# A written table of rooms for the raw weight chunks, and three GpSimd passes moved to later blocks

**Trace summary.** How to read it: one execution, slowest core, us unless ns; L and a number is a source line. 1 busy time by engine, 2 the same in 40 slices (tenths; PEclk the granted TensorE clock), 3 DMA queues, 4 the chain that set the end, 5 groups by cost and what they waited for, 6 DMA issues and landing times.

```text
span 1276.4 us, 15286 instructions; the slowest of 8 cores (1264.9 to 1276.4 us)
## 1 busy us (share of the span) xinstructions
PE 1116.1 (87%) x5424; PEld 849.0 (67%) x5424; DVE 999.8 (78%) x1367; ACT 680.7 (53%) x882; POOL 73.8 (6%) x66
## 2 busy tenths in 40 slices
PE   4676898999999999999899999995798988888784
PEld 1222587888888888888777788754566655555453
DVE  4787656887878888885879856588899999787776
ACT  3776544343443534333555443464687877676763
POOL 0323300000000000000034000001000000000000
PEclk9889799999999999999999999897898999898997
DMA  8999655877687776863246677788899999999992
GB/s 280 309 322 335 212 178 194 249 231 258 226 279 243 251 261 231 278 212 104 65 151 192 196 273 222 276 282 296 289 330 335 326 332 334 329 327 335 335 328 82
DMA packets 87195, 328.32 MB, mean 257 GB/s; under 512 B 9936, under 2 KB 10576, under 8 KB 83024
## 3 DMA queue, kind: packets, MB, share of 16 engines
q1 hardware_dynamic: 84528, 320.53, 76.8%
q10 hardware_dynamic: 2592, 6.82, 1.6%
HBM read 326.78 MB, written 0.52 MB: 256 GB/s over the span
## 4 chain that ended last, share of the span: by engine, by line
PE 32%; DVE 29%; DMA 23%; issue 7%; ACT 5%; DVEq 2%; POOL 1%; ACTq 0%; SPq 0%; POOLq 0%
DVE w L1384 16%; PE acc L759 13%; DMA rawb<-wstream 9%; PE sc L903 6%; DMA raw<-wstream 6%; DMA adab<-wada_late 4%; DVE adab L1714 4%; ACT w L1062 4%; PE acc L964 3%; DMA xst<-xc 2%; PE acc L921 2%; PE qb L779 1%; DVE g L1568 1%; PE tb L744 1%; PE sc L850 1%
## 5 line engine op out<-in xcount | busy, mean ns | idle before, releaser
L759 PE MATMUL acc<-x,w 128*128 128x512 f32 (+1 forms) x1920 | 370.9, 351 | 2.0 <-DVE w L1384 2.0
L1384 DVE TENSOR_TENSOR w<-rawb,w 128x1024 fp32r<-128x1024 f32 x264 | 315.2, 1243 | 49.2 <-ACT w L1062 48.1
L759 PEld LDWEIGHTS acc<-x,w 128*128 128x128 f32 x1920 | 308.6, 189 | 49.7 <-issue 2.3
L1062 ACT ACTIVATE w<-rawb 128x1024 fp32r<-128x1024 f32 x264 | 267.0, 1051 | 56.2 <-DMA rawb<-wstream 37.7
L1062 ACT ACTIVATE w<-raw 128x1024 fp32r<-128x1024 f32 (+1 forms) x142 | 147.9, 1048 | 165.3 <-DMA raw<-wstream 95.8
L1384 DVE TENSOR_TENSOR w<-raw,w 128x1024 fp32r<-128x1024 f32 (+1 forms) x142 | 171.2, 1215 | 75.4 <-ACT w L1062 74.6
L964 PE MATMUL acc<-w,fhl 128*128 128x512 f32 x512 | 148.1, 436 | 25.9 <-DVE w L1384 22.0
L1714 DVE CUSTOM_DVE_ANT_0 adab<-adab,silrow 128x1024 f32<-128x1024 f32 x128 | 156.0, 1220 | 14.3 <-DMA adab<-wada_late 13.4
L1026 PE MATMUL sc<-w,uhl 128*128 128x512 f32 x512 | 148.5, 431 | 19.3 <-DVE w L1384 10.5
L964 PEld LDWEIGHTS acc<-w,fhl 128*128 128x128 f32 x512 | 100.1, 207 | 66.1 <-ACT w L1062 28.5
L1026 PEld LDWEIGHTS sc<-w,uhl 128*128 128x128 f32 x512 | 97.8, 205 | 69.3 <-issue 37.0
(11 more groups left out here) (228 smaller groups left out, 1104.0 us busy)
## 6 DMA issues: line engine op xcount, KB each, us to landing
rawb<-wstream SPq DMA_DIRECT2D x270, 512.0 KB, 18.5
adab<-wada_late SPq DMA_DIRECT2D x128, 512.0 KB, 4.7
raw<-wstream SPq DMA_DIRECT2D x97, 512.0 KB, 5.1
adar<-wada_early SPq DMA_DIRECT2D x32, 1024.0 KB, 10.3
raw<-wown SPq DMA_DIRECT2D x41, 512.0 KB, 5.2
xst<-xc ACTq DMA_DIRECT2D x16, 384.0 KB, 9.6
raw<-wsmall SPq DMA_DIRECT2D x4, 384.0 KB, 15.4
adar<-wsmall SPq DMA_DIRECT2D x4, 384.0 KB, 9.2
```

Source lines behind the costliest of these rows:

```text
L759: ins = pe.matmul(bank[:, lo:hi], w2[slot_of(n)][:, w, kk * P:(kk + 1) * P], token_tiles(CK * j + kk, x)[:, lo // P:hi // P, :, :], start= ...
L1062: act.activation(whi(slot)[:, 0:width(n)], buf[:, 0:width(n)], ACT.Copy).then_inc(S["hi_ready"], 1)
L1384: tt(wlo(slot)[:, 0:w], raw_of(n)[0][:, 0:w], w2[slot].bitcast(f32)[:, 0, 0:w], ALU.subtract).then_inc(S["lo_ready"], 1)
```

**Starting point.**

- time, median of 3 runs: 1281.12 us (1280.07 to 1355.87)
- time of the profiled execution: 1278.17 us
- its span, slowest core (core 4): 1276.4 us (the cores: 1264.9 to 1276.4)
- TensorE busy (matmul): 1116.1 us, 87%
- VectorE busy: 999.8 us, 78%
- ScalarE busy: 680.7 us, 53%
- GpSimd busy: 73.8 us, 6%
- moved by DMA: 328.32 MB, mean 257 GB/s
- chain that ended last: TensorE 32%, VectorE 29%, DMA 23%
- loads of the ring (`rawb<-wstream`): 270, 512 KB each, 18.5 us from issue to landing

**Reference program.**

```python
def finish_layer(h, mixed, gt1, sh2, sc2, gt2, w_out, ln1_g, ln1_b, w_ff1, w_ff2, ln2_g, ln2_b):
    y = mixed @ w_out
    h = layer_norm(ALPHA * h + gt1 * y, ln1_g, ln1_b)
    u = modulate(h, sh2, sc2)
    ff = jnp.square(jax.nn.relu(u @ w_ff1)) @ w_ff2
    return layer_norm(ALPHA * h + gt2 * ff, ln2_g, ln2_b)
```

**Patch.** The ring of 29 buffers is replaced by a table of 41 rooms, worked out once in Python: the 29, and 12 more places in memory that is idle for a while (`map0` to `map2`, `own0` to `own2`, `ybuf0`, `ybuf1`, `mix0`, `mix1`, `gate`, `xo`). Six of them, the maps and the own places, are used once; the others go round with the rest, and `ybuf0` and `ybuf1` also once before. Each feed-forward chunk behind the first five takes the room that is freed first, and waits for its last holder alone. GpSimd's three skip passes wait for the start of the blocks 11, 12 and 13, one each. The constants are `AHEAD_BASES` = 27 and `RAW_A` = 2.

```diff
--- before.py
+++ after.py
@@ -103,6 +103,7 @@
 OUT_CHUNKS = 2 * KT
 FF0 = OUT0 + OUT_CHUNKS
 BLOCKS = DFF // 512
+SKIP_BLOCK = 11
 FF1_CHUNKS = FF2_CHUNKS = 8
 N_CHUNKS = FF0 + BLOCKS * (FF1_CHUNKS + FF2_CHUNKS)
 
@@ -173,6 +174,11 @@
     return FF0 + FF1_CHUNKS + 16 * b + FF1_CHUNKS + i if b < BLOCKS - 1 else N_CHUNKS - FF2_CHUNKS + i
 
 
+BASES = 29
+AHEAD_BASES = BASES - RAW_A
+ONE_SHOT_OUT = 3
+ONE_SHOT_FF = 3
+ROW_ENDS = 9
 WHOLE_CHUNKS = {OUT0 + c for c in WHOLE}
 SPLIT_LATE = [n for n in range(OUT0, N_CHUNKS) if n not in WHOLE_CHUNKS]
 
@@ -180,6 +186,34 @@
 def split_before(n):
 
     return n - sum(w < n for w in WHOLE_CHUNKS)
+
+
+def _rooms():
+
+    room, last = {}, {}
+    for i in range(OUT_AHEAD):
+        room[OUT0 + i] = f"ybuf{i}"
+    for i in range(AHEAD_BASES):
+        room[OUT0 + OUT_AHEAD + i] = i
+    for i in range(ONE_SHOT_OUT):
+        room[FF0 - ONE_SHOT_OUT + i] = f"map{i}"
+    for i in range(ONE_SHOT_FF):
+        room[FF0 + i] = f"own{i}"
+    for i in range(RAW_A):
+        room[FF0 + ONE_SHOT_FF + i] = AHEAD_BASES + i
+    assert len(room) == FF0 - OUT0 + ONE_SHOT_FF + RAW_A
+    free = [(n + RING_B * (n in WHOLE_CHUNKS), n, r) for n, r in room.items() if r in range(BASES)]
+    free += [(OUT0 + 14, None, "gate"), (FF0 - 0.5, None, "mix0"), (FF0 - 0.4, None, "mix1")]
+    free += [(FF0 - 0.3, None, "ybuf0"), (FF0 - 0.2, None, "ybuf1"), (FF0 - 0.1, None, "xo")]
+    for n in range(FF0 + ONE_SHOT_FF + RAW_A, N_CHUNKS):
+        choice = min((f for f in free if n < N_CHUNKS - ROW_ENDS or f[2] not in ("ybuf0", "ybuf1")), key=lambda f: f[0])
+        free.remove(choice)
+        last[n], room[n] = choice[1], choice[2]
+        free.append((n, n, choice[2]))
+    return room, last
+
+
+ROOM, FORMER = _rooms()
 
 
 def build(nc, xc, xown, small, const, masks, wada_early, wada_late, wsmall, wown, wstream, out):
@@ -341,6 +375,15 @@
     rawb += raw
     RAW_B = len(rawb)
 
+    assert RAW_B == BASES and IN_VALUES == AHEAD_BASES
+
+    rooms = {i: rawb[i] for i in range(BASES)}
+    for name, place in [(f"map{i}", hg_place + 4 * CW * i) for i in range(3)] + [
+            ("own0", own_place + 8 * CW), ("own1", own_place), ("own2", own_place + 4 * CW),
+            ("ybuf0", da_place), ("ybuf1", da_place + 4 * CW), ("mix0", x_place), ("mix1", x_place + 4 * CW),
+            ("gate", x_place + 8 * CW), ("xo", diag_place + 4 * (D // 2))]:
+        rooms[name] = nc.alloc_sbuf_tensor_at(f"raw_{name}", [P, CW], f32, offset=place)
+
     def rawb_step(i):
 
         return i // 3 if i < AT_ONCE else FREED[i - AT_ONCE]
@@ -397,7 +440,7 @@
         "u_full", "u_hi", "u_ready", "skip_ready", "f1_ready", "f_full", "ff_ready", "fhi_ready", "f_ready",
         "out_ready", "out_stored")}
     raw_loaded = [nc.alloc_semaphore(f"raw_loaded{i}") for i in range(RAW_A + IN_PLACE)]
-    rawb_loaded = [nc.alloc_semaphore(f"rawb_loaded{i}") for i in range(RAW_B)]
+    room_loaded = {r: nc.alloc_semaphore(f"room_loaded_{r}") for r in rooms}
     main_free = [S["main_free0"], S["main_free1"]]
 
     def whi(slot):
@@ -414,8 +457,7 @@
         if n < OUT0:
             m = n if n < EARLY else n - IN_PLACE
             return raw[m % RAW_A], raw_loaded[m % RAW_A], 16 * (m // RAW_A + 1)
-        slot = (n - OUT0) % RAW_B
-        return rawb[slot], rawb_loaded[slot], 16 * ((n - OUT0) // RAW_B + 1)
+        return rooms[ROOM[n]], room_loaded[ROOM[n]], 16 * sum(ROOM[m] == ROOM[n] for m in range(OUT0, n + 1))
 
     def ring_at(n):
 
@@ -630,6 +672,11 @@
                     values_load(m + 2)
                 for _ in range(ADA_STEPS.get(m, 0)):
                     ada_next()
+                if m == DA_STEP + 2:
+
+                    sp.wait_ge(S["o_full"], 1)
+                    for i in range(OUT_AHEAD):
+                        load(OUT0 + i)
                 for i in range(IN_VALUES):
                     if m < KT or rawb_step(i) != m - KT:
                         continue
@@ -640,16 +687,29 @@
                         sp.wait_ge(S["ada_summed"], ADA_TURNS)
                     else:
                         sp.wait_ge(S["y_full"], m + 1)
-                    load(OUT0 + i)
+                    load(OUT0 + OUT_AHEAD + i)
                 if m == VALUES - 1:
                     sp.dma_start(xo[:, :, :], xown).then_inc(S["xo_loaded"], 16)
-            for n in range(OUT0 + IN_VALUES, N_CHUNKS):
-                if n < OUT0 + RAW_B:
-                    sp.wait_ge(S["lo_ready"], OUT0 - RAW_A + n - OUT0 - IN_VALUES + 1)
-                elif n - RAW_B in WHOLE_CHUNKS:
-                    sp.wait_ge(S["chunk_used"], n - RAW_B + 1)
+            sp.wait_ge(S["y_full"], VALUES)
+            for n in range(OUT0 + OUT_AHEAD + AHEAD_BASES, FF0 + ONE_SHOT_FF):
+                load(n)
+            for i in range(RAW_A):
+                sp.wait_ge(S["lo_ready"], OUT0 - RAW_A + i + 1)
+                load(FF0 + ONE_SHOT_FF + i)
+            for n in range(FF0 + ONE_SHOT_FF + RAW_A, N_CHUNKS):
+                former = FORMER[n]
+                if former is None and ROOM[n] == "gate":
+                    sp.wait_ge(S["scaled"], 2)
+                elif former is None and ROOM[n] in ("mix0", "mix1"):
+                    sp.wait_ge(S["chunk_used"], FF0)
+                elif former is None and ROOM[n] in ("ybuf0", "ybuf1"):
+                    sp.wait_ge(S["y_turned"], 2)
+                elif former is None:
+                    sp.wait_ge(S["h_summed"], 2)
+                elif former in WHOLE_CHUNKS:
+                    sp.wait_ge(S["chunk_used"], former + 1)
                 else:
-                    sp.wait_ge(S["lo_ready"], split_before(n - RAW_B) + 1)
+                    sp.wait_ge(S["lo_ready"], split_before(former) + 1)
                 load(n)
 
         @block.gpsimd
@@ -691,10 +751,13 @@
 
             pool.wait_ge(S["rstd_ready"], 1)
             pool.wait_ge(S["u_ready"], 2)
+            pool.wait_ge(S["chunk_used"], ff1_chunk(SKIP_BLOCK, 0))
             pool.tensor_tensor(hacc[:, :, :], hacc[:, :, :], per_token(rstd[:, :]), ALU.mult)
             pool.drain()
+            pool.wait_ge(S["chunk_used"], ff1_chunk(SKIP_BLOCK + 1, 0))
             pool.tensor_tensor(hacc[:, :, :], hacc[:, :, :], per_feature(lnab[:, 2, :]), ALU.mult)
             pool.drain()
+            pool.wait_ge(S["chunk_used"], ff1_chunk(SKIP_BLOCK + 2, 0))
             pool.tensor_tensor(hacc[:, :, :], hacc[:, :, :], per_feature(lnab[:, 3, :]), ALU.add).then_inc(S["skip_ready"], 1)
 
         @block.tensor
@@ -1251,6 +1314,8 @@
 
             def values_taken(n):
                 act.wait_ge(S["chunk_used"], V0 + KT * (n + 1))
+                if n == 1:
+                    act.wait_ge(S["lo_ready"], split_before(OUT0 + OUT_AHEAD - 1) + 1)
                 for half in range(2):
                     parts = acc_all[:, 1024 * half:1024 * (half + 1)].rearrange("p (h w c) -> p h w c", w=2, c=HV)
                     heads = ybuf[:, 512 * half:512 * (half + 1)].rearrange("p (h c) -> p h c", c=HV)
@@ -1912,6 +1977,7 @@
                 dve.drain()
                 over_features(hacc[:, t, :], sums[:, :] if i else rstd[:, :]).then_inc(S["h_summed"], 1)
 
+            dve.drain()
             projected(0)
             rows_copy(FF0)
             for m in splits(FF0)[:2]:
```

**After the run.** The edit saved 1.2% of the run time.

The changed kernel takes 1268.09 us (median of 4 runs, 1267.42 to 1269.6) against 1283.34 us before (median of 4 runs, 1280.07 to 1355.87). One run of the kernel before, 1355.87 us, fell in a slow state that lifts its median; that of the other three is 1281.12 us, and the ratio leaves the slow run out. The ratio is 0.9877, 95% interval 0.9829 to 0.9925: faster by 1.2%, clear of noise and within 2%. The profiled execution took 1268.72 us, its slowest core (core 3) has a span of 1266.7 us.

A forecast was written before the change was run, and what follows sets the result against it. The prediction took the feed-forward's weight stream through the DMA engines as the bound. From 1281.1 us it took 16 us of filled idle time, counting 0 for the GpSimd passes: 1265 us, 8 times in 10 between 1259 and 1275.

The forecast's parts named there:

- the stream sets the end in the feed-forward, with room left on VectorE: Feed-forward: a block of weights takes 25.3 us to load, VectorE's passes 20.86 us, so DMA sets the end.
- the gain is idle time of the queue before the feed-forward: Between 800 and 920 us: 18.9 us of idle DMA time, of which 16 us counted as filled by added rooms.
- two early rooms: Rooms in ybuf, open before token gathering ends near 817 us: 3.7 of the first 6.6 us idle counted.
- moving the GpSimd passes frees about 5 us of VectorE: Split passes from 887 us: without the GpSimd collision VectorE gains about 5 us, counted as 0 us of time.
- all idle time was put down to missing rooms: Before the feed-forward: twelve added rooms, each worth 1.58 us of stream, at most 19.0 us, fill idle time.
- The strongest way to the other side: Loads issue in one order; a late-released room holds all behind it, some 8 us more idle, 1289 us; no separate chance given.
- the passes cost nothing in blocks 11 to 13: Feed-forward blocks 11 to 13: moved GpSimd passes fall near or behind where VectorE's lead is used up, costing 0 us.

The follow-up runs named there:

- second comparison: The changed kernel unaltered, run again on another chip against the kernel before: ratio 0.9911 (0.9884 to 0.9939).

**Why the prediction came close, and where it was wrong.**

The prediction was 1265 us, 16 us less than before; the change took the kernel from 1283.34 to 1268.09 us, ratio 0.9877 (0.9829 to 0.9925), and in a second comparison 0.9911 (0.9884 to 0.9939). The main cause of the outcome: behind the values the stream of weights sets the end, and the change removed 10.2 of the 11.7 us for which the DMA engines stood idle there, and moved 1.4 MB (4.2 us at 330 GB/s) ahead of that point. Idle time is the length of a stretch times one minus its DMA share, as the mean of the 8 cores. By a mark inside the kernel, the last matmul that turns the values (near 827 us), the rest of the kernel became 13.3 us shorter, 449.4 to 436.1 us. Three things removed the idle time: the GpSimd passes out of the way of the splits (about 4 us), the order in which rooms are reused (about 4 us), and six more rooms in the ring behind the norm (the rest).

- That the stream sets the end in the feed-forward, with room left on VectorE, was right. The DMA share from 920 us until the stream ends is 0.98 to 1.01 in both kernels. VectorE's blocks kept their 20.86 us, and only lead for longer: the first long wait for the stream in the chain came at 1106.5 us instead of 1063.7 us.
- That the gain is idle time of the queue before the feed-forward was right, and its size nearly so. It was put at 16 us; by the idle time and the moved bytes it is 14.4 us, by the mark 13.3 us. Of it, 3.7 us were counted between 800 and 830 us for two early rooms, though two chunks take only 3.2 us, and they did not appear there (DMA share 0.78 before, 0.79 after). The two early chunks ran ahead of it instead: from the first turn of the values to 40 us before the last one, the idle time fell from 9.4 to 6.8 us.
- A step that failed: moving the GpSimd passes frees about 5 us of VectorE, "but the stream sets the end, so I count 0 us". The 5 us were right (ten splits in 11.5 instead of 17.05 us), the 0 was not. Behind the norm the stream waits for buffers, and these splits are what frees them. With the passes moved alone, the idle time of the stream fell by 4.1 us; with the rooms alone and the passes left behind the norm, 3.5 us of idle time came back. Some 4 us of what the prediction gave to the rooms belong to the passes.
- The second step that failed: all idle time was put down to missing rooms, at up to 1.58 us for each of twelve, 19.0 us at most. Rooms used once and rooms that go round did not count alike. With the passes moved, a kernel with the table's order and six rooms used once had 1.8 us less idle time, and was no shorter from the mark on (444.5 us against 444.1 us with the passes alone, both put at a stream of 330.9 GB/s). Its gap right behind the values was closed (0.2 instead of 4.2 us), but the stream then met the full ring sooner and stopped for 5.5 instead of 3.4 us. With six rooms that go round in their place the stop was gone, 7.0 us less idle time in all, and the distance 438.6 us.
- Of these 7.0 us, 3.7 us are not the rooms' at all, and the prediction had no term for them. In the kernel before, the load that follows a whole chunk in its buffer waits 9.3 us for TensorE to use that chunk, with all later loads behind it. The table gives it a room that is free already. The gap of the stream behind the values went from 4.2 to 0.5 us before any added room was in use. No kernel had this order alone; the share is read from the waits in the traces.
- The early use of `ybuf` alone brought nothing: beside the six rooms that go round it put the stream 4.5 us ahead, the idle time rose by 3.9 us, and the distance stayed at 438.6 and 438.7 us. With the rooms used once behind it, the two brought 1.5 to 3 us.
- The strongest way to the other side was that one wait for a room that is released late holds up all loads behind it. It did not come with the change: the DMA share from 830 to 890 us is 0.99 and 1.00. It was in the kernel before, in the waits for whole chunks, and the change removed it. A small cost is there: from the first to the last turn of the values the changed kernel takes 79.2 instead of 78.1 us. It comes with the early use of `ybuf`: the four traces with it have 79.2 to 79.5 us, the four without it 78.1 to 78.4 us. By the code, ScalarE there waits for both splits of `ybuf`'s chunks before it overwrites them; that it is this wait was not tried.
- That the passes cost nothing in blocks 11 to 13 was right: they run at 1110, 1134 and 1160 us, where VectorE's lead ends, and the DMA share stays at 0.99 to 1.01.

So the total was close in part by luck. The idle time that was counted is real and most of it went, but some 4 us of it went with the passes, counted at nothing, and some 4 us with the order of reuse, not counted at all; the rooms did correspondingly less.

**What to carry to other kernels.**

Where a stream of loads sets the end, look for the moments at which it has no free buffer, and ask what frees the next one, and whether the load at the head waits for a buffer that is freed late while others are free already. An engine with slack over the whole stage can still be the one that matters in those few microseconds. An extra buffer is worth its transfer only if it is still there when the stream stops, so a deeper ring counts. One early use mostly does not, until the last stop is gone; then every gap counts, and a lead must have a room to go on into. A change that swaps a ring for a table changes the order of reuse as well, and that deserves a run of its own. When runs scatter by more than the effect, measure from a mark inside the kernel to its end, and count idle DMA time beside it.

**What the runs showed of the hardware.**

A GpSimd pass beside VectorE's two-input passes doesn't slow all of them evenly. In the kernel before, the ten splits of core 4 behind the norm (ns min/median/max):

```profile
L1384 DVE TENSOR_TENSOR w<-rawb,w x10: 1212/1216/3414, 887.0 to 902.9; 128x1024 fp32r<-128x1024 f32 x10
```

and the three passes of GpSimd (start us, us):

```profile
887.28 3.24 POOL L694 TENSOR_TENSOR hacc<-hacc,rstd 128x1024 f32<-128x1024 f32 x1 [193.67 <-DVE uhl L1891]
890.66 2.70 POOL L696 TENSOR_TENSOR hacc<-hacc,lnab 128x1024 f32<-128x1024 f32 x1
893.50 2.70 POOL L698 TENSOR_TENSOR hacc<-hacc,lnab 128x1024 f32<-128x1024 f32 x1
```

Seven splits take their usual 1.22 us. The three others start at 888.18, 891.52 and 894.36 us, each during a GpSimd pass, and take 3.41, 2.92 and 2.92 us; each ends 1.08 us after that pass has ended. That is 5.6 us more in all, beside 8.64 us of GpSimd work. The Trainium skill, page "SBUF — State Buffer", section "Who interferes with whom", says that a VectorE instruction with two SBUF inputs contends with a GpSimd instruction that reads SBUF, and that such contention is an exclusive lock. The trace agrees: a split that starts during a pass is done only about as long after the pass as a split usually takes.

The rate of the saturated stream was not the same in all traces: 330.5 and 330.9 GB/s for the changed kernel and before, 327.2 to 328.2 GB/s in the four kernels that ran together on one chip, 331.7 and 332.4 GB/s in the two that ran together on another. At 136.7 MB that is up to 6.5 us, more than most of the effects studied here.
